# Padding rows of an indirect scatter-add: dropped by the bound, or added to spare rows

### What does this kernel compute?

```python
    for e in range(N_EXPERTS):
        hdn = jax.nn.silu(xf @ w1[e]) * (xf @ w3[e])
        acc = acc + combine[:, e:e + 1] * (hdn @ w2[e])
...
    x = _layer_norm(DEEPNORM_ALPHA * x + f, ln2_g, ln2_b)
```

### What was edited?

The highest row that the scatter accepts is moved from the last half row of the real tokens (2T - 1 = 1151) to the last half row of the buffer with its spare rows (2(T + 64) - 1 = 1279). The indices of empty slots are the same as before and now lie within the bound, so their rows of zeros are added to the spare rows, which nothing reads. An index out of bounds is now flagged as an error where it was passed over silently; no index is out of bounds any more.

```diff
                 g.indirect_dma_start(out=half_rows[:, :],
                                      out_offset=bass.IndirectOffsetOnAxis(ap=scatter_idx[:, 0:1], axis=0),
                                      in_=ye[u], in_offset=None, bounds_check=last_row,
-                                     oob_is_err=False, compute_op=ALU.add).then_inc(scattered, 16)
-
-            last_row = pool.to_reg(2 * T - 1)
+                                     oob_is_err=True, compute_op=ALU.add).then_inc(scattered, 16)
+
+            last_row = pool.to_reg(2 * (T + SLOTS) - 1)
```

### What did one profiled run look like?

One profiled execution on the slowest core, in us unless ns is written; L12 is line 12 of the kernel. 1 busy time (PEld: TensorE's weight loads), 2 busy tenths in 40 slices (PEclk: granted clock), 3 DMA queues, 4 the chain that ended last, 5 costly groups with the idle time before them and its releaser, 6 DMA issues.

```text
span 744.5 us, 10874 instructions
## 1 busy us (share of the span) xinstructions
PE 667.2 (90%) x4540; PEld 459.6 (62%) x4540; DVE 222.2 (30%) x433; ACT 137.9 (19%) x238; POOL 75.7 (10%) x107
## 2 busy tenths in 40 slices
PE   5999999999989999999999998988989798897910
PEld 5999999878855656656656555555455464554500
DVE  4561575347585120120110110101101012010027
ACT  3332324102223120110111110201102011020220
POOL 1000000000001101111111110101011010110124
PEclk8999999999899999999999999999999999999965
DMA  9633033752768999999999999999999999999743
GB/s 260 195 107 129 2 114 134 320 226 85 305 256 316 388 411 411 410 408 411 405 414 412 399 417 405 404 412 400 414 411 415 405 406 411 411 412 403 286 135 128
DMA packets 56049, 238.12 MB, mean 320 GB/s; under 512 B 7027, under 2 KB 11635, under 8 KB 39128
## 3 DMA queue, kind: packets, MB, share of 16 engines
q1 hardware_dynamic: 50351, 230.10, 77.6%
q0 software_dynamic: 4752, 4.74, 3.6%
q10 hardware_dynamic: 921, 2.94, 1.0%
HBM read 227.73 MB, written 13.94 MB: 325 GB/s over the span
## 4 chain that ended last, share of the span: by engine, by line
PE 58%; DMA 24%; SPq 10%; DVE 6%; ACT 1%; issue 1%; DVEq 0%; POOLq 0%; ACTq 0%
DMA blocks<-in_w 21%; PE ps L647 16%; PE ps L477 13%; PE ps L667 10%; SPq L341 8%; PE ps L534 7%; PE ps L623 6%; SPq L346 2%; PE ps L635 2%; DMA x_tok<-in_x_prompt 1%; PE ps L605 1%; PE ps L558 1%; PE ps L655 1%; DVE blocks L1426 1%; DVE blocks L1424 1%
## 5 line engine op out<-in xcount | busy, mean ns | idle before, releaser
L647 PE MATMUL ps<-blocks,ln 128*64 128x256 f32 x2112 | 238.0, 382 | 19.7 <-DMA blocks<-in_w 19.0
L647 PEld LDWEIGHTS ps<-blocks,ln 128*64 128x64 f32 x2112 | 156.7, 138 | 101.0 <-issue 32.2
L667 PE MATMUL ps<-blocks,hT 128*64 128x512 f32 x528 | 123.9, 600 | 10.2 <-DMA blocks<-in_w 9.6
L1363 DVE SCALAR_TENSOR_TENSOR h_rows<-silu,slot_gate,ps 128x256 f32<-128x256 f32 x33 | 15.8, 480 | 222.4 <-PE ps L647 222.4
L667 PEld LDWEIGHTS ps<-blocks,hT 128*64 128x64 f32 x528 | 34.6, 136 | 69.6 <-issue 52.6
L1014 POOL DMA_INDIRECT expert_sums<-ye,scatter_idx x33 | 52.0, 1576 | 202.0 <-ACT ye L746 197.1
L623 PE MATMUL ps<-x_high,hot 128*128 128x512 f32 x160 | 64.0, 400 | 0.0
L623 PE MATMUL ps<-x_low,hot 128*128 128x512 f32 x160 | 62.5, 391 | 0.0
L746 ACT ACTIVATE ln<-ps 128x512 f32<-128x512 f32 (+1 forms) x70 | 39.0, 584 | 108.3 <-PE ps L623 62.6
L1368 DVE COPY hT<-ps 128x256 f32<-128x256 f32 x33 | 14.0, 425 | 120.6 <-PE ps L655 120.6
L746 ACT ACTIVATE ye<-ps 128x512 f32<-128x512 f32 x33 | 19.7, 597 | 163.1 <-PE ps L667 148.4
(11 more groups left out here) (187 smaller groups left out, 554.9 us busy)
## 6 DMA issues: line engine op xcount, KB each, us to landing
blocks<-in_w SPq DMA_DIRECT2D x99, 2048.0 KB, 26.6
blocks<-in_w_in SPq DMA_DIRECT2D x3, 2048.0 KB, 10.4
blocks<-in_w_out SPq DMA_DIRECT2D x2, 2048.0 KB, 7.8
expert_sums<-x_tok ACTq DMA_DIRECT2D x5, 512.0 KB, 2.8
x_tok<-in_x_prompt SPq DMA_DIRECT2D x4, 512.0 KB, 5.5
blocks<-in_w_in SPq DMA_DIRECT2D x4, 512.0 KB, 10.8
blocks<-expert_sums SPq DMA_DIRECT2D x4, 512.0 KB, 5.7
out<-blocks SPq DMA_DIRECT2D x4, 512.0 KB, 2.7
```

The lines of the kernel that those rows point to most:

```text
L647: mm = pe.matmul(ps[64 * g:64 * g + 64, bank, 0:FH], x, w[:, k, g * FH:(g + 1) * FH], start=(k == 0), stop=(k == KD - 1))
L667: mm = pe.matmul(ps[64 * g:64 * g + 64, BY, :], hT[:, k % 2, k // 2 * SLOTS:(k // 2 + 1) * SLOTS], w[:, k, g * DH:(g + 1) * DH], start=(k ...
L1363: v.scalar_tensor_tensor(h_rows, silu, slot_gate[:, bass.DynSlice(seq, 1)], ps[:, B3, 0:FH], ALU.mult, ALU.mult).then_inc(h_ready, 1)
```

### What were the times without the change?

| What | Before |
|---|---|
| median of 3 runs | 746.45 us |
| the profiled execution, its time | 746.45 us |
| its span | 744.5 us |
| PE busy | 667.2 us (90%) |
| PE weight load busy | 459.6 us (62%) |
| DVE busy | 222.2 us (30%) |
| ACT busy | 137.9 us (19%) |
| POOL busy | 75.7 us (10%) |
| mean granted TensorE clock | 0.968 |
| DMA moved | 238.12 MB, mean 320 GB/s |

### What did the forecast say?

The prediction took the weight stream on the DMA engines as the bound. Padding rows add 9.6 us by bytes, or 10 us by queue time (at most 22), and the last scatter perhaps 1 us: 755 us, range 747 to 767.

### What happened to the run time?

The edit cost 1.5% of the run time.

The changed kernel takes 758.60 us (758.09 to 759.09, 4 runs) against 746.56 us (745.30 to 748.36, 4 runs) for the kernel before: ratio 1.0153, 95% interval 1.0130 to 1.0178. It is slower by 12.0 us. The profiled execution took 756.73 us, with a span of 754.7 us (744.5 before); the mean granted TensorE clock was 0.963 (0.968 before).

What follows compares the result with a forecast made beforehand.

Steps and rivals of the forecast that it cites:

- The bound stream: From 235 to 600 us the weight stream keeps all 16 DMA engines busy at 400 to 410 GB/s, binding the kernel.
- Padding rows already had packets, so none are added and 1920 grow: In the software queue, 4752 packets are 33 times 144, so 1920 existing small packets become real 2 KB additions.
- A small packet costs some 50 ns, a real row 133 ns, so the addition is 10 us: In the software queue, pricing by queue time with an estimated 50 ns per dropped row's packet: 10 us added.
- the upper bound: In the software queue, if small packets cost nothing, a real row costs 186 ns and 1920 more add 22 us.
- The sum's first term: On the DMA engines, 3.93 MB of new rows at 408 GB/s take 9.6 us.
- Time added to the DMA engines reaches the end almost whole: Where the weight stream binds, DMA time added by the padding rows should lengthen the kernel by almost all of it.
- The side terms: Outside the stream, the scatters' order adds little and the last scatter might grow by 1 us.
- The scatters' own order: In the expert stage, it adds little: one lands in 8.6 us, an expert takes about 14.5, the queue's engine idles 197.
- The last scatter: At the chain's end, the only bare scatter, 3.7 us, might grow by 1 us.
- rival way: Either dropping rows is itself slow (chance of faster 0.07), or dropped packets cost nearly real ones' time (within 0.5%, 0.28).
- the slow path: In the queue's handling and error reporting, dropping rows is slow, so scatters get cheaper: 742 us; chance of faster 0.07.
- cost nearly what an added one does: In the software queue, dropped packets already cost nearly what real ones do, so nothing moves; chance within 0.5% 0.28.

### Why was the prediction right, and which of its steps were not?

The measured 758.6 us is near the forecast 755 us and within its range of 747 to 767, but two of its steps were wrong, in opposite directions, and partly cancelled. The bound stream was foreseen; that the number came so close is partly luck.

**The main cause.** The weight stream keeps the DMA engines full in the expert stage, at 400 to 410 GB/s and a DMA share of 1.01 to 1.02, so the 1920 added rows push the weight blocks back: the 95th of 99 blocks is complete 8.9 us later, and the last scatter takes 1.14 us more, together nearly all of the 10.2 us between the two profiled spans. With only half of each w1 and w3 block loaded, TensorE idled 0.7 us before its largest group of matmuls (19.7 us in the kernel before), and the same additions cost 1.9 us (711.85 to 713.74 us) in place of 12.0, most of it the longer last scatter. With the bound moved alone and the flag untouched the kernel took 758.48 us, so the flag does nothing measurable. The rest is decided engine by engine: a block is ready when the slowest of 16 DMA engines has brought its share. The Trainium skill, page "DMA: Bandwidth & Descriptors", section "Why a DMA increments its semaphore by 16 and not by 1", says that the engines of one DMA finish independently and each count the semaphore up by one. The trace agrees that they finish independently: before, the 16 completions of the 95th block lie between 671.8 and 685.2 us.

**"Padding rows already had packets, so none are added and 1920 grow": right.** The software queue has 4752 packets in both kernels, and the trace before has 1920 of 8 bytes.

**"A small packet costs some 50 ns, a real row 133 ns, so the addition is 10 us": wrong.** No run shows a small packet of 50 ns: a dropped row takes 9.4 ns, and a row read, added and written 178 ns. The term is 20.7 us of each engine (3.6% of 744.5 us to 6.3% of 754.7 us), nearly the 22 us that the prediction had named as the upper bound. It could have been read in advance, since the trace before lists single packets. The sum's first term, 3.93 MB at 408 GB/s or 9.6 us, measured by bytes, and bytes were the wrong measure: with the rows written and not added, a row takes 80 ns, and the same 3.91 MB cost 6.6 us (733.31 to 739.88 us) in place of 12.0.

**"Time added to the DMA engines reaches the end almost whole": wrong, and the step that saved the number.** Of 20.7 us for the mean engine 12.0 us arrived. The real rows were spread unevenly over the engines. Tiles fill from slot 0, and if each engine takes two neighbouring partitions of every 32 (no trace names the engine of a packet; a near variant gives nearly the same counts), an engine has 76 to 196 of them. The padding brings each to 264, so it loads most the engines that were ahead. For the 95th block the first engine's end moved by 20.5 us, the mean by 14.3 us, the last one's by 8.9 us. Two experiments show that this is the cause. When the padding rows of slots 48 to 63 were dropped again, half of the additional bytes went, but the kernel took 760.76 us, and eight engines finished the last block 10.7 to 14.4 us behind the other eight, as if they had kept all their rows. When the slots were dealt evenly over the engines and the padding rows dropped, with the same rows and bytes as before, it took 740.82 us instead of 746.54 us; adding the padding rows to that one brought it to 758.57 us, 17.75 us more.

**What is left of the 20.7 us.** They are for all 33 scatters, and not all of these stand ahead of a block that TensorE waits for. The rows of the first two had moved when the 15th block arrived, and the last three started after the 95th, the last that the chain of work waits for. The 28 between them add 1498 rows, 94 for each engine on the mean. From the 15th to the 95th block the mean engine falls back by 15.8 us, which is 169 ns for each row, just the 178 ns of an addition less the 9 ns of a dropped row. The slowest engine falls back by 9.3 us for 50 more rows by the count; with the slots dealt evenly it is 14.2 us for 86: 186 and 165 ns for a row, so an added row delays the stream by about its whole packet. The same skill page, section "Queues, rings and completion order", says that an engine takes its queues in turn, a packet at a time. The delay of about one packet for each row agrees with that, but no run shows the order of the packets on an engine. So of the 20.7 us 4.9 lie outside that stretch, 6.5 go into the slack of engines that were ahead, and 9.3 reach the 95th block. The changed kernel's 15th block had come 0.4 us earlier, and behind the 95th block it takes 1.3 us more: that is the 10.2 us between the two spans. The medians are 12.0 us apart; where the rest lies was not measured.

**The side terms: right.** The scatters' own order did not bind: landing went from 8.6 to 9.2 us where a tile takes about 14.5 us, and GpSimd still idled 188 us (197 us before) for ScalarE's copies of the results into `ye`. The last scatter grew by 1.14 us, where 1 us was forecast. Neither rival way came true. Dropping a row is not the slow path, and a dropped row does not cost nearly what an added one does: it is almost free.

### What carries over to other kernels?

When a saturated DMA stream shares its engines with a scatter, price the scatter's rows by the packet times in the trace, not by bytes, and ask how evenly they are spread over the engines: the most loaded engine decides. The 16 completions of a load show the skew. Drop padding rows by the bound where you can, since a dropped row cost 9 ns here against 178 ns for an added one, and order the rows so that those that stay are spread evenly. An engine's time that looks lost to padding can partly be slack behind a skew, and removing the skew was worth 5.7 us here with no byte less.

### What was not expected of the hardware?

- An indirect DMA with accumulation took 178 ns of an engine for each 2 KB row; written plainly, two rows went in one 4 KB packet of 160 ns.
- The 16 DMA engines drifted 13 us apart over the expert stage of the kernel before although each load is split over all of them (0.8 us to 1.8 us apart at the stage's start, 8.4 us at the 50th block).
- The profile page's count of bytes written to HBM is 13.94 MB in both kernels, though the software queue moved 4.74 MB in one and 8.65 MB in the other. For rows dropped by the bound the queue's own bytes are the ones to read.
